# Unread identity products on TensorE in three waits of a two-layer decoder trunk

**Profiler page.** One profiled execution on the slowest core, in us unless ns is written; L12 is line 12 of the kernel. 1 busy time (PEld: TensorE's weight loads), 2 busy tenths in 40 slices (PEclk: granted clock), 3 DMA queues, 4 the chain that ended last, 5 costly groups with the idle time before them and its releaser, 6 DMA issues.

```text
span 1581.5 us, 22668 instructions
## 1 busy us (share of the span) xinstructions
PE 1528.9 (97%) x7738; PEld 1279.1 (81%) x7738; DVE 1233.4 (78%) x1457; ACT 1085.2 (69%) x1310; POOL 25.9 (2%) x21
## 2 busy tenths in 40 slices
PE   7989899999999898999999999999999999999996
PEld 6768799999877677888888888888888888888885
DVE  4577544455567557999999999999999999999996
ACT  5555444444466545788788788788878888888875
POOL 0000000000000000000000000000000000000000
PEclk9999999999999998999999999999999999999998
DMA  8433365556543366999999999999999999999960
GB/s 321 170 114 117 113 235 186 184 186 213 186 138 137 144 247 228 365 388 352 394 386 351 393 387 350 393 387 350 399 384 349 400 381 351 397 382 352 404 263 29
DMA packets 193177, 454.90 MB, mean 288 GB/s; under 512 B 8160, under 2 KB 12128, under 8 KB 192864
## 3 DMA queue, kind: packets, MB, share of 16 engines
q1 hardware_dynamic: 190288, 443.69, 76.4%
q0 software_dynamic: 2832, 10.49, 2.6%
HBM read 447.33 MB, written 6.82 MB: 287 GB/s over the span
## 4 chain that ended last, share of the span: by engine, by line
PE 94%; DVE 4%; ACT 1%; issue 1%; DMA 0%; SPq 0%; DVEq 0%; ACTq 0%
PE bank L278 29%; PE bank L280 28%; PE bank L279 28%; PE bank L1793 2%; DVE w_lo L291 1%; PE bank L358 1%; PE bank L1218 1%; PE bank L765 0%; PE bank L754 0%; PE bank L337 0%; PE bank L1564 0%; PE bank L1571 0%; PE bank L1209 0%; PE bank L1248 0%; DMA h<-x_dram 0%
## 5 line engine op out<-in xcount | busy, mean ns | idle before, releaser
L291 DVE TENSOR_TENSOR w_lo<-ring,w_hi 128x1024 fp32r<-128x1024 f32 (+1 forms) x834 | 1006.4, 1220 | 248.3 <-ACT w_hi L287 202.3
L287 ACT ACTIVATE w_hi<-ring 128x1024 fp32r<-128x1024 f32 (+1 forms) x834 | 880.5, 1060 | 335.5 <-PE bank L280 335.2
L278 PE MATMUL bank<-w_hi,xe_hi 128*128 128x512 f32 x896 | 354.4, 396 | 3.2 <-DVE w_lo L291 1.8
L280 PE MATMUL bank<-w_hi,xe_lo 128*128 128x512 f32 x896 | 350.4, 391 | 0.0
L279 PE MATMUL bank<-w_lo,xe_hi 128*128 128x512 f32 x896 | 349.5, 390 | 0.0
L278 PEld LDWEIGHTS bank<-w_hi,xe_hi 128*128 128x128 f32 x896 | 168.7, 188 | 37.3 <-DVE w_lo L291 1.9
L280 PEld LDWEIGHTS bank<-w_hi,xe_lo 128*128 128x128 f32 x896 | 168.5, 188 | 36.0
L279 PEld LDWEIGHTS bank<-w_lo,xe_hi 128*128 128x128 f32 x896 | 168.9, 188 | 34.2
L278 PE MATMUL bank<-w_hi,hT_hi 128*128 128x512 f32 x448 | 177.5, 396 | 0.0
L280 PE MATMUL bank<-w_hi,hT_lo 128*128 128x512 f32 x448 | 176.0, 393 | 0.0
L279 PE MATMUL bank<-w_lo,hT_hi 128*128 128x512 f32 x448 | 175.7, 392 | 0.0
(11 more groups left out here) (289 smaller groups left out, 1431.7 us busy)
## 6 DMA issues: line engine op xcount, KB each, us to landing
ring<-m_gate_dram SPq DMA_DIRECT2D x112, 1024.0 KB, 6.1
ring<-m_up_dram SPq DMA_DIRECT2D x112, 1024.0 KB, 6.6
ring<-m_down_dram SPq DMA_DIRECT2D x112, 1024.0 KB, 6.3
ring<-f_gate_dram SPq DMA_DIRECT2D x14, 1024.0 KB, 5.0
ring<-f_up_dram SPq DMA_DIRECT2D x14, 1024.0 KB, 5.0
ring<-f_down_dram SPq DMA_DIRECT2D x14, 1024.0 KB, 4.9
ring<-ab_w_in_dram SPq DMA_DIRECT2D x12, 1024.0 KB, 5.6
ring<-cd_w_in_dram SPq DMA_DIRECT2D x11, 1024.0 KB, 5.0
```

The lines of the kernel that those rows point to most:

```text
L278: nc.tensor.matmul(out_, a_hi, b_hi, start=first, stop=False, **kw)
L280: return nc.tensor.matmul(out_, a_lo, b_hi, start=False, stop=last, **kw)
L287: nc.scalar.activation(w_hi[:, buf, 0:width], src, ACT.Copy).then_inc(hi_ready, 1)
L291: nc.vector.tensor_tensor(w_lo[:, buf, 0:width], src, f32(w_hi[:, buf, 0:width]), ALU.subtract).then_inc(split_ready, 1)
```

**Old kernel.**

- median of 3 runs: 1580.72 us (1580.5 to 1583.03)
- the profiled execution's own time: 1583.32 us, span 1581.5 us
- busy: PE, PEld, DVE, ACT: 97%, 81%, 78%, 69%
- chain that ended last: PE, DVE, ACT: 94%, 4%, 1%
- granted TensorE clock, whole span: 0.983
- granted clock, 183.0 to 188.5, 188.5 to 192.5, 192.5 to 200.0 us: 0.88, 0.50, 0.90
- granted clock, 586 to 592, 592 to 600, 600 to 610 us: 0.83, 0.50, 0.82
- granted clock, 610 to 620, 620 to 624, 624 to 628 us: 1.00, 0.58, 0.99
- granted clock, 1562 to 1568, 1568 to 1575 us: 1.00, 0.61
- granted clock, each stretch between 628 and 1565 us: 1.00

**Reference program.**

```python
def reference(x, ab_norm, ab_w_in, ...):
    h = x
    for layer in range(DEPTH):
        i = layer // 2
        if layer % 2 == 0:
            h = h + _mixer_mla_retention(_rmsnorm(h, ab_norm[i]), ab_w_in[i], ...)
            h = h + _swiglu(_rmsnorm(h, ffn_norm[i]), ffn_w_gate[i], ffn_w_up[i], ffn_w_down[i])
        else:
            h = h + _mixer_swa_stickbreak(_rmsnorm(h, cd_norm[i]), cd_w_in[i], swa_sinks[i], cd_w_out[i])
            h = h + _moe(_rmsnorm(h, moe_norm[i]), moe_router[i], moe_w_gate[i], ...)
    return _rmsnorm(h, final_norm)

def _rmsnorm(x, g):
    return x * rsqrt(mean(x * x, axis=-1) + EPS) * g

def _moe(h, router, w_gate, w_up, w_down):
    logits = xf @ router                     # 256 tokens, 8 experts, 2 of 8 for each token
    top_logits, top_idx = lax.top_k(logits, TOP_K)
    gates = jax.nn.softmax(top_logits, axis=-1)
    # each token's row goes to its experts, (silu(x Wg) * (x Wu)) Wd, and back, times its gate
```

**Change tried.** A new helper issues float32 products of the 128x128 identity with the first 512 columns of the constants into a bank that nobody reads before it is overwritten. It is called ahead of three waits of TensorE: 6 products at the norm of use 1 ahead of `xn_done`, 7 in the routing between the logits and `sel_done`, 2 in `scatter` ahead of `y_done`.

```diff
+        def keep_busy(bank, count):
+
+            for _ in range(count):
+                nc.tensor.matmul(pb[bank], const("ident"), cst[:, 0:512], start=True, stop=True)
+
         def norm_pe(pe, use):
...
                 if use == 1 and k == 0:
+                    keep_busy(7, 6)
                     pe.wait_ge(xn_done, 2)
...
             def scatter():
+                keep_busy(7, 2)
                 pe.wait_ge(y_done, part + 1)
                 pe.wait_ge(pickT_done, part + 1)
...
             ins.then_inc(logits_banked, 1)
+            keep_busy(4, 7)
             pe.wait_ge(sel_done, 1)
             s0, s1 = sel[:, 0:NE], sel[:, NE:2 * NE]
             nc.tensor.matmul(pb[5][:, 0:8], const("strict"), s0, start=True, stop=True)
```

**Estimate beforehand.** The three places lie on the path that sets the end, and the 950 us of experts follow their start one for one. 2.6 lost - 1.7 - 0.2 gives about +0.7 us: 1581.4 us, from 1578.8 to 1584.4.

**After the run.** Change in run time: +0.15%.

Over 20 runs of each kernel the median went from 1580.47 us to 1583.58 us (1580.24 to 1584.67). The ratio is 1.0015 with a 95% interval of 1.001 to 1.0021: 2.4 us slower, between 1.6 and 3.3 us. Runs of one kernel spread over some 5 us, so the ratio is the figure to use; and the one profiled execution after (span 1580.9 us) is by itself 0.6 us shorter than the one before.

The account below looks back on a forecast made before the run.

Parts of the forecast that it names:

- lost in the routing: Routing: seven dummies last about 8 us, hold the counting until about 600 instead of 594.82; experts' first product 2.6 us later.
- gained at the norm: Norm: six warm dummies end before the release and the clock should hold; of 2.7 us, 1.7 us gained after evictions.
- gained at the scattering: Scattering: VectorE waits only 0.17 us for the last product, so 0.2 us gained.
- the sign of the sum: Whole kernel: about 0.7 us slower, within 0.2%; chances faster 0.10, same 0.72, slower 0.18.
- what the clock gives back: Routing, behind the dummies: the gathering at full clock gives back 3 us, but VectorE's splits start only after the places.
- the first 4.5 us of them at half clock: Routing: of the seven dummies' about 8 us, some 4.5 us run cold first; all would take 5.6 us warm, 11 cold.
- VectorE's chain of 8.5 us: Routing, from the counting to the experts' first product: VectorE's four splits, then the rows' split, need about 8.5 us.

**Why the prediction was right on the whole, and which terms were off.**

The forecast was 1581.4 us, within 0.2% of the kernel before, as a sum of 2.6 us lost in the routing, 1.7 gained at the norm and 0.2 gained at the scattering. The kernel came to 1583.58 us in the median, a ratio of 1.0015 (1.001 to 1.0021), 2.4 us slower: the sign of the sum and the place of each term held, and the loss was larger than put. That the sign held owes something to luck: the forecast slowdown, 0.7 us, was a small difference of larger terms and smaller than its error of 1.7 us, which happened to go the same way.

**The main cause: the products in the routing outlast their wait.** TensorE takes its products in order. Before, its wait there was 2.66 us. Seven products of the identity took about 8 us, so the five counting products, released at 591.66 us, started at 596.87. Everything up to the experts' first product hangs on them, and the experts behind took 962.46 us before and 962.43 after, so the delay reached the end. From the routing's turning to the experts' first product the time grew from 19.55 to 23.24 us. With the routing's products alone it was 23.26 us and the kernel 1.0016 times as long as before (1.0006 to 1.0027); with one product instead of seven, all else as changed, the stage was 19.55 us again and the kernel 0.9991 times as long (0.9982 to 1.0). The difference of these last two kernels, the whole change and the one with a single product, is 3.8 us of time against 3.69 us of stage, closer than the intervals of the two ratios would let one expect.

**The step that was mis-sized: what the clock gives back.** The forecast gave the seven products 8 us, the first 4.5 us of them at half clock, a figure for which it had no row; they held the counting 7.96 us, some 3.9 of them at half clock. It put the counting about 5.2 us late, and it was 5.6 us late in its stage (13.84 us from the routing's turning to the counting, against 8.24 before). The forecast then let the gathering behind run at full clock, so that VectorE's chain of 8.5 us, from the counting on, would end last; 2.6 us of the 5.2 were to come back. Only 1.9 of the 5.6 did. The granted clock was 1.00 while the counting ran, but the engine then waited 1.37 us for the pick matrix, and from 599.4 to 602.0 us the clock stood at 0.52. The gathering took 5.44 us instead of 6.23, and the chain 9.40 us instead of 11.31. That is why 3.7 us were lost and not 2.6. That the forecast's chain was itself well sized is shown by a kernel with fourteen products there and none elsewhere: the clock stayed up in its profiled execution, the gathering took 3.81 us and the chain 8.30 us.

**The norm: right in mechanism, a little too large.** Six products end 0.58 us ahead of the release, the granted clock stays at 1.00, and the turning takes 1.97 us instead of 3.68. The forecast reckoned 5.4 us at half clock as 2.7 us to gain and took 1 us off for the evictions of ScalarE and VectorE; behind the faster turning TensorE now indeed waits 0.62 us for VectorE's `xT_lo`. The stage up to the next norm took 243.46 or 243.47 us in all three profiled kernels with these products, and 245.15, 244.02 and 245.31 us in the three without: 1.4 us gained on average, not 1.7, because the execution that the forecast read had one of the longer cold stretches. The time of the kernel with these products alone could not show it (ratio 0.9998, 0.9989 to 1.0007).

**The scattering: larger than put, and small.** The forecast read one wait of 0.17 us of VectorE and put 0.2 us. From the first scattering product to the end took 12.20 and 12.34 us with the two products and 12.64 to 12.91 us in four executions without, 0.55 us on average.

The three terms as measured, +3.7, -1.4 and -0.55 us, add up to +1.8 us, inside the 1.6 to 3.3 us of the ratio. What remains to its middle, 0.6 us, is within the spread of single executions and was not traced further.

**Why one profile could not show it.** The profiled execution of the changed kernel was shorter than that of the kernel before, 1580.9 against 1581.5 us. Its 188 us ahead of the first change were 1.66 us shorter, in code that is the same: from 80 to 100 us the granted clock was 0.91 before and 1.00 after, and nearly all of the 1.66 us came there. The second layer's attention, where nothing was changed either, took 154.6 and 154.9 us in the two executions with a granted clock of 0.94 from 440 to 560 us, 152.7 and 152.9 us in the two with 0.97, and 151.2 and 151.5 us in the two with 0.99. Cold stretches fall in other places, and last for other times, from one execution to the next. The Trainium skill, "TensorE: Matmul & The Clock Gate", part "The HAM clock gate", section "What's actually happening", says that the clock gate's measuring runs freely and does not start anew with a kernel, so that the place where the clock rises changes from run to run; these traces agree that the place changes: TensorE's first split products came to their full pace (a start every 0.13 us, not every 0.24) at 16.8 us in one of the six executions and at 19.9 us in another. For that first rise the products have to be read and not the column of the granted clock, which misses some cold stretches: after, it says 1.00 from 10 to 20 us, while the products started 0.24 us apart up to 19.1 us.

**What to carry to other kernels.**

A product that nobody reads is free only while it ends before the wait does: count how many fit at the clock that the engine has when the wait begins, not at the clock that they are meant to bring. Six fitted into a wait of 5.73 us that began at full clock, and one into a wait of 2.66 us that began at half clock; seven in the latter cost 3.7 us. For gains of one or two microseconds, compare stage lengths between starts that both traces share, since a single execution can move more than that in stages that nobody touched.

**What the runs showed of the hardware.**

- The clock fell while TensorE was counted busy without a gap: in the changed kernel from 586.0 to 588.9 us the router's products of 8 columns filled 2.90 of 2.90 us, and the granted clock was 0.50 (1.2 GHz, one half of 2.4). From 582 to 586 us it had been 0.98, with 3.50 of 4.00 us busy. So the wait behind them began cold.
- It also fell just after the products meant to hold it: 1.00 up to 599.4 us, 0.52 from there to 602.0 us, after five small counting products and 1.37 us of waiting. Behind fourteen products instead of seven, the same counting and the same wait left it at 1.00 in the one execution profiled (603.2 to 607.0 us).
- A float32 product of 512 columns was dear. At full clock one started 0.86 us after the other (six took 5.31 us), against 0.23 us between two starts of the split products of 512 columns (from 1569.04 us on). The Trainium skill, "FP8 and Floating Point Precision", section "TensorE Precision Notes", says of true FP32 that it takes four passes through the array, and the trace comes near it: 0.86 over 0.23 is 3.7.
